# Two dense layers: token-major products with 512 moving columns over half of k, in place of 256 columns over all of k

### Which function is being tuned?

```python
for l in range(DEPTH):                                   # DEPTH = 2
    (aq, ak, av, bq, bk, bv, br, blr, cb, cc, ch, gate) = jnp.split(x @ w_in, IN_OFFSETS, axis=-1)   # bv, br
    y_a = swa_sink_attention(aq, ak, av, sink, pos_bias)
    o = gla_chunk_state(bq * GLA_DK ** -0.5, bk, bv, log_a)
    y_b = jax.nn.silu(br) * (o * lax.rsqrt(jnp.mean(o * o, -1, keepdims=True) + LN_EPS) * gla_gain)
    y_c = cb * causal_depthwise_conv(cc * ch, conv_w)
    merged = sum(sigmoid(gate + b_merge)[:, :, i] * (y @ w_branch[i]) for i, y in enumerate((y_a, y_b, y_c)))
    x = layer_norm(alpha * x + merged @ w_out, ln1_g[l], ln1_b[l])                                   # w_out
    q = x @ w_q
    k, v = jnp.split(mem @ w_kv, 2)                                                                  # v
    o = softmax(q @ k.T * X_HEAD_DIM ** -0.5) @ v                                                    # 4 heads
    x = layer_norm(alpha * x + o @ w_o, ln2_g[l], ln2_b[l])                                          # w_o
    x = layer_norm(alpha * x + (swiglu(x) if l == 0 else moe_swiglu(x)), ln3_g[l], ln3_b[l])
```

### What was edited?

The value and gate projections of the gated linear attention (`bv`, `br`), the output projection (`out`), and the values and the output projection of cross attention (`xv`, `xw`) use a new form. A unit holds 512 output columns over half of k (512 rows). Two units make one product of 512 columns, one bank for each token tile, and TensorE issues 24 matmuls of 512 columns for a unit. Banks are taken with the first unit of the pair. In `out` and `xw` the first halves of k of both column halves come first, then the second halves. The evictions wait for the second unit of the pair and take one bank at a time; the residual is added in two halves of 512 columns with two tiles each, and the norm's statistics come in two groups rather than four. 32 units, 16 in each layer, change form. Number and size of the units stay.

```diff
@@ -116,16 +116,16 @@
         p.unit((l, "lr"), floats=KD * P)
         p.unit((l, "q", 0))
         p.unit((l, "q", 1))
-        p.unit((l, "bv", 0))
+        p.unit((l, "bv", 0), n=2)
         for c in range(NC):
             p.step((l, "scores", c))
-        p.unit((l, "bv", 1))
+        p.unit((l, "bv", 1), n=0)
         p.step((l, "z"))
         p.unit((l, "bq"))
-        p.unit((l, "br", 0))
+        p.unit((l, "br", 0), n=2)
         p.step((l, "cum"))
         p.step((l, "end"))
-        p.unit((l, "br", 1))
+        p.unit((l, "br", 1), n=0)
...
@@ -149,14 +149,15 @@
                 p.unit((l, "branch", half, b), n=2)
         for n in range(4):
             p.step((l, "memT", n), rounded=True)
-        for n in range(4):
-            p.unit((l, "out", n))
+        for h in range(2):
+            for m in range(2):
+                p.unit((l, "out", m, h), n=0 if h else 2)
         for n in range(l, 4):
             p.unit((l, "xk", n))
         for i in range(4):
             p.step(("xT", l, 1, i), rounded=True)
-        p.unit((l, "xv", 0))
-        p.unit((l, "xv", 1))
+        p.unit((l, "xv", 0, 0), n=2)
+        p.unit((l, "xv", 0, 1), n=0)
         p.unit((l, "xq", 0))
         p.unit((l, "xq", 1))
...
         p.step((l, "xs", 0))
...
-        p.unit((l, "xv", 2))
+        p.unit((l, "xv", 1, 0), n=2)
         p.step((l, "xs", 3))
         p.step((l, "xp", 2))
         p.step((l, "xo", 1))
-        p.unit((l, "xv", 3))
+        p.unit((l, "xv", 1, 1), n=0)
         p.step((l, "xp", 3))
         p.step((l, "xo", 2))
         p.step((l, "xo", 3))
-        for n in range(4):
-            p.unit((l, "xw", n))
+        for h in range(2):
+            for m in range(2):
+                p.unit((l, "xw", m, h), n=0 if h else 2)
         if l == 0:
...
+        def half_rows(w, l, c0, half):
+            return w[l, 512 * half:512 * half + 512, c0:c0 + 512].rearrange("(k p) n -> p k n", p=P)
...
-                ready((l, "bv", 0))
+                ready((l, "bv", 1))
                 if l:
                     act.wait_ge(ln_pool, 3)
-                done(act.activation(bv[:, :, 0:256], pb((l, "bv", 0))[:, :], ACT.Copy), (l, "bv", 0))
-                ready((l, "bv", 1))
-                done(act.activation(bv[:, :, 256:512], pb((l, "bv", 1))[:, :], ACT.Copy), (l, "bv", 1))
+                for i in range(TT):
+                    done(act.activation(bv[:, i, :], pb((l, "bv", 0), i)[:, :], ACT.Copy), (l, "bv", 0), i)
...
-                def xattn_v(n):
-                    ready((l, "xv", n))
-                    done(act.activation(xv[:, :, 256 * n:256 * n + 256], pb((l, "xv", n))[:, :], ACT.Copy), (l, "xv", n))
+                def xattn_v(m):
+                    ready((l, "xv", m, 1))
+                    for i in range(TT):
+                        done(act.activation(xv[:, i, 512 * m:512 * m + 512], pb((l, "xv", m, 0), i)[:, :], ACT.Copy),
+                             (l, "xv", m, 0), i)
...
-            def add_residual(key, n, ahead=SPLIT):
-
-                ready(key, ahead)
-                dst = x[:, :, 256 * n:256 * n + 256]
-                done(dve.scalar_tensor_tensor(out=dst, in0=dst, scalar=ALPHA,
-                                              in1=pb(key)[:, :].rearrange("p (t n) -> p t n", t=TT),
-                                              op0=ALU.mult, op1=ALU.add), key)
-                b, m = dense.bank[key][0]
-                dve.wait_ge(drained[b], m + 1)
-                for i in range(TT):
-                    ins = dve.bn_stats(stats[:, i, n, :], x[:, i, 256 * n:256 * n + 256])
+            def add_residual(l, name, nth, ahead):
+
+                for m in range(2):
+                    key = (l, name, m, 0)
+                    cols = slice(512 * m, 512 * m + 512)
+                    rest_until(dense.before[(l, name, m, 1)] + (ahead if m else SPLIT))
+                    for i in range(TT):
+                        if i == 0:
+                            dve.wait_ge(tile_done, 2 * nth + m + 1)
+                        else:
+                            dve.wait_ge(*product((l, name, m, 1)))
+                        done(dve.scalar_tensor_tensor(out=x[:, i, cols], in0=x[:, i, cols], scalar=ALPHA,
+                                                      in1=pb(key, i)[:, :], op0=ALU.mult, op1=ALU.add), key, i)
+                        b, n = dense.bank[key][i]
+                        dve.wait_ge(drained[b], n + 1)
+                        ins = dve.bn_stats(stats[:, i, m, :], x[:, i, cols])
                 link(ins)
 
             for i in range(4):
@@ -1191,8 +1200,8 @@
...
-                for n in range(4):
-                    add_residual((l, "out", n), n)
-                layer_norm(3 * l, 4)
+                add_residual(l, "out", 2 * l, SPLIT)
...
-                for n in range(4):
-                    add_residual((l, "xw", n), n, ahead=1 if n == 3 else SPLIT)
-                layer_norm(3 * l + 1, 4)
+                add_residual(l, "xw", 2 * l + 1, 1)
...
+            def token_form_half(key, first, a_hi, a_lo, before_tile=None, first_tile=None):
+
+                half = key[-1]
+                hi, lo = (w.rearrange("p (k n) -> p k n", k=4) for w in begin(key))
+                for i in range(TT):
+                    dst = pb(first, i)[:, :]
+                    for k in range(4):
+                        kk = 4 * half + k
+                        toks = slice(P * i, P * i + P)
+                        if before_tile and i == 0 and k % 2 == 0:
+                            before_tile(kk // 2)
+                        last = product3(dst, a_hi[:, kk, toks], a_lo[:, kk, toks], hi[:, k, :], lo[:, k, :],
+                                        kk == 0, kk == KD - 1)
+                    if first_tile is not None and half and i == 0:
+                        last.then_inc(first_tile, 1)
+                last.then_inc(unit_done, 1)
+
...
-                for n in range(4):
-                    token_form((l, "out", n), merged_hi, merged_lo,
-                               (lambda k: pe.wait_ge(merged_ready, 4 * l + k + 1)) if n == 0 else None)
+                for h in range(2):
+                    for m in range(2):
+                        token_form_half((l, "out", m, h), (l, "out", m, 0), merged_hi, merged_lo,
+                                        (lambda k: pe.wait_ge(merged_ready, 4 * l + k + 1)) if m == 0 else None, tile_done)
...
-                for n in range(2):
-                    token_form((l, "xv", n), memT_hi, memT_lo)
+                for h in range(2):
+                    token_form_half((l, "xv", 0, h), (l, "xv", 0, 0), memT_hi, memT_lo)
...
-                    after((l, "xv", h))
+                    for i in range(TT):
+                        after((l, "xv", h // 2, 0), i)
...
-                for n in range(4):
-                    token_form((l, "xw", n), xoT_hi, xoT_lo, (lambda h: after((l, "xo", h))) if n == 0 else None)
+                for h in range(2):
+                    for m in range(2):
+                        token_form_half((l, "xw", m, h), (l, "xw", m, 0), xoT_hi, xoT_lo,
+                                        (lambda k: after((l, "xo", k))) if m == 0 else None, tile_done)
```

More of the change, by code:

```diff
@@ L434, in hybrid_layers @@
         ffn_done = sem("ffn_done")
+        tile_done = sem("tile_done")
         merged_ready = sem("merged_ready")
@@ L487, in source @@
                 return feature_tile(w_in, l, C_BK if name == "bk" else C_BQ)
-            cols = {"bv": C_BV, "br": C_BR, "cc": C_CC, "ch": C_CH, "cb": C_CB}
+            if name in ("bv", "br"):
+                return half_rows(w_in, l, C_BV if name == "bv" else C_BR, key[2])
+            cols = {"cc": C_CC, "ch": C_CH, "cb": C_CB}
             if name in cols:
@@ L500, in source @@
             if name == "out":
-                return feature_tile(t["w_out"], l, 256 * key[2])
-            if name in ("xk", "xv"):
-                return feature_tile(t["w_xkv"], l, 256 * key[2] + (D if name == "xv" else 0))
+                return half_rows(t["w_out"], l, 512 * key[2], key[3])
+            if name == "xv":
+                return half_rows(t["w_xkv"], l, D + 512 * key[2], key[3])
+            if name == "xk":
+                return feature_tile(t["w_xkv"], l, 256 * key[2])
             if name == "xq":
@@ L506, in source @@
             if name == "xw":
-                return feature_tile(t["w_xo"], l, 256 * key[2])
+                return half_rows(t["w_xo"], l, 512 * key[2], key[3])
             if name == "fg":
@@ L667, in layer_norm @@
                 if n % 3 == 1:
-                    pool.wait_ge(*product((n // 3, "xw", 3)))
+                    pool.wait_ge(*product((n // 3, "xw", 1, 1)))
                 load_gains(n)
@@ L800, in _ @@
                 act.activation(sk[:, :, :], sk[:, :, :], ACT.Exp).then_inc(expd, 1)
[L801 to L806, removed]
                 ready((l, "cum"))
@@ L811, in _ @@
```

(44 more changed lines are left out.)

### What does the profiler show before the change?

The page is one execution under the profiler, slowest core; times in us unless marked ns, Lnnn a source line. Parts: engine busy times, 40 slices in busy tenths (PEclk is TensorE's granted clock), DMA queues, the critical chain, the costliest instruction groups (busy, mean ns, idle before and its releaser), DMA issues.

```text
span 1995.9 us, 29370 instructions
## 1 busy us (share of the span) xinstructions
PE 1914.0 (96%) x11642; PEld 1712.8 (86%) x11642; DVE 1484.8 (74%) x1204; ACT 1130.7 (57%) x906; POOL 99.9 (5%) x70
## 2 busy tenths in 40 slices
PE   8999999899989999998799999999999999999996
PEld 7999999899879999987678888888888888888885
DVE  4785674655556855664798988889888899888896
ACT  4543444333336444443476776767767677676773
POOL 3000020200022000011200000000000000000001
PEclk9999999899999999999699999999999999999998
DMA  9655544355555475542499999999999999999992
GB/s 263 197 179 185 192 151 145 135 183 185 190 164 169 133 214 182 190 148 85 151 345 334 351 372 350 356 348 352 368 351 353 351 351 373 341 355 355 357 366 102
DMA packets 297578, 512.56 MB, mean 257 GB/s; under 512 B 25096, under 2 KB 142264, under 8 KB 297488
## 3 DMA queue, kind: packets, MB, share of 16 engines
q1 hardware_dynamic: 293888, 501.25, 72.7%
q0 software_dynamic: 3200, 9.83, 1.6%
q10 hardware_dynamic: 400, 0.20, 0.0%
HBM read 509.80 MB, written 1.44 MB: 256 GB/s over the span
## 4 chain that ended last, share of the span: by engine, by line
PE 86%; DVE 8%; issue 3%; ACT 2%; DMA 0%; PEld 0%; DVEq 0%; PEldq 0%; SPq 0%; ACTq 0%
PE bank L1565 27%; PE bank L1567 26%; PE bank L1566 26%; DVE w_lo L1362 2%; PE bank L1881 2%; ACT w_hi L915 1%; DVE xT_hi L1016 1%; PE bank L1934 1%; DVE acc L1497 1%; PE bank L1779 1%; PE bank L1800 1%; ACT w_hi L728 0%; PE bank L1625 0%; DMA x<-x 0%; DVE eh L1488 0%
## 5 line engine op out<-in xcount | busy, mean ns | idle before, releaser
L1362 DVE TENSOR_TENSOR w_lo<-raw,w_hi 128x2048 fp32r<-128x2048 f32 x288 | 654.1, 2296 | 83.5 <-ACT w_hi L915 81.8
L915 ACT ACTIVATE w_hi<-raw 128x2048 fp32r<-128x2048 f32 x288 | 550.6, 1917 | 98.7 <-PE bank L1567 98.6
L1000 DVE TENSOR_TENSOR w_lo<-raw,w_hi 128x2048 fp32r<-128x2048 f32 (+1 forms) x141 | 326.4, 2317 | 317.0 <-ACT w_hi L728 316.2
L728 ACT ACTIVATE w_hi<-raw 128x2048 fp32r<-128x2048 f32 (+1 forms) x141 | 268.2, 1904 | 470.5 <-PE bank L1567 453.2
L1565 PE MATMUL bank<-xT_hi,w_hi 128*128 128x256 f32 x1200 | 347.4, 289 | 18.7 <-DVE xT_lo L1017 18.5
L1565 PE MATMUL bank<-w_hi,xe_hi 128*128 128x512 f32 x896 | 355.8, 397 | 5.5 <-DVE w_lo L1362 4.6
L1567 PE MATMUL bank<-w_hi,xe_lo 128*128 128x512 f32 x896 | 350.1, 391 | 0.0
L1566 PE MATMUL bank<-w_lo,xe_hi 128*128 128x512 f32 x896 | 349.7, 390 | 0.0
L1566 PE MATMUL bank<-xT_lo,w_hi 128*128 128x256 f32 x1200 | 343.4, 286 | 0.0
L1567 PE MATMUL bank<-xT_hi,w_lo 128*128 128x256 f32 x1200 | 343.2, 286 | 0.0
L1565 PEld LDWEIGHTS bank<-xT_hi,w_hi 128*128 128x128 f32 x1200 | 234.1, 195 | 23.4 <-issue 15.9
(11 more groups left out here) (326 smaller groups left out, 2701.6 us busy)
## 6 DMA issues: line engine op xcount, KB each, us to landing
raw<-w_e_gu SPq DMA_DIRECT2D x192, 1024.0 KB, 7.4
raw<-w_e_d SPq DMA_DIRECT2D x96, 1024.0 KB, 7.4
raw<-w_in SPq DMA_DIRECT2D x50, 1024.0 KB, 5.3
raw_more<-w_e_gu SPq DMA_DIRECT2D x32, 1024.0 KB, 7.4
raw<-w_ff_gu SPq DMA_DIRECT2D x22, 1024.0 KB, 5.1
raw<-w_xkv SPq DMA_DIRECT2D x16, 1024.0 KB, 5.4
raw_more<-w_e_d SPq DMA_DIRECT2D x16, 1024.0 KB, 7.3
raw<-w_ff_d SPq DMA_DIRECT2D x11, 1024.0 KB, 4.8
```

The source lines that it names most:

```text
L728: act.activation(w_hi[:, u % SPLIT, 0:f], raw[:, u % RAW, 0:f], ACT.Copy).then_inc(hi_ready, 1)
L915: act.activation(w_hi[:, u % SPLIT, :], place, ACT.Copy).then_inc(hi_ready, 1)
L1000: dve.tensor_tensor(w_lo[:, u % SPLIT, 0:f], raw[:, u % RAW, 0:f], w_hi[:, u % SPLIT, 0:f].bitcast(F32), ALU.subtract).then_inc(lo_ready, 1)
L1362: dve.tensor_tensor(w_lo[:, u % SPLIT, :], expert_raw(i)[1], w_hi[:, u % SPLIT, :].bitcast(F32), ALU.subtract).then_inc(lo_ready, 1)
```

### How fast was the old version?

| | |
|---|---|
| time, median of 3 (lowest to highest) | 1997.38 us (1996.12 to 1997.67) |
| the profiled execution's own span | 1995.9 us |
| TensorE busy | 1914.0 us (96%) |
| VectorE busy | 1484.8 us (74%) |
| ScalarE busy | 1130.7 us (57%) |
| mean DMA rate over the span | 257 GB/s |
| 256-column matmuls with memT stationary (cross attention values), mean of one | 283 ns |
| 512-column matmuls with hT stationary (dense feed-forward), mean of one | 389 ns |
| layer 0: output projection; cross attention output | ends near 254 us; near 370.7 us |
| first to last of the dense layers | 0 to about 950 us, the experts after it |

### Faster or slower?

About level: a run takes 0.26% less time than it did.

The changed kernel takes 1992.55 us (1990.95 to 1993.48, ten runs) against 1997.38 us, a ratio of 0.9974 with a 95% interval of 0.9965 to 0.9983: 4.8 us less, where 7.4 were forecast. The profiled execution took 1991.54 us, and its span is 1989.7 us against 1995.9.

The account below looks back on a forecast made before the run. TensorE was taken to bound the two dense layers; 10.2 - 1.3 + 3.0 - 3.5 - 1.0 = 7.4 us saved, so 1990.0 us, range 1986.0 to 1995.0.

Parts of the forecast that it names:

- Fewer, wider matmuls: In 32 units of the dense layers: halving the matmuls saves 0.32 us a unit, 10.2 us in all.
- The part that hides: First two cross attention value units of each layer: what these four save comes back in the xT_lo wait, minus 1.3 us.
- Beginning the output projection with half of k: Output projection: the wait of 1.5 us a layer for the last merged_lo should vanish, plus 3.0 us.
- The later values: Third attention output now needs the value pair; one output of 1.7 us a layer is no longer hidden, minus 3.5 us.
- The wide residual halves: Before cross attention's norm, layer 0: they queue behind a weight split, 2.9 us later, 1.9 of it slack; minus 1.0 us.
- The strongest way to slower: Late VectorE holds banks the next unit needs; norm chains grow 3 to 4 us in four places, near 2002 us; slower 0.06.

### Why was the prediction right, and where it was off?

The main cause of the outcome: halving the number of matmuls in 32 weight units, with the same columns moved, gives 9.0 us. The new order of the output projection gives 3.5 more, and the later values at the third attention output take back 6.9, of which half is TensorE at half clock. The forecast of 1990.0 us, 7.4 faster, had the direction right and missed the size by 2.6 us.

- **Fewer, wider matmuls save 0.32 us a unit, 10.2 us in all, less 1.3 us that hide in the wait for xT_lo: right.** It was read from the ends of units, 5.76 and 5.44 us, and not from the printed 283 and 389 ns of one matmul, by which 768 pairs would have given 136 us (768 x 177 ns). With each wide matmul issued as two of 256 columns, and all else as changed, the kernel took 2001.59 us against 1992.55: 9.0 us for what the forecast put at 8.9. The part that hides showed too: the long wait for xT_lo behind the first value pair grew by 0.6 us in each layer.
- **Beginning the output projection with half of k removes a wait of 1.5 us a layer: right, and a little more.** The wait for the last merged tile went from 3.0 us to none. With narrow matmuls in the new order the projection took 23.11 us against 24.87: 1.76 us a layer. The printed idle time of 1.5 us starts at a matmul's end; from start to start the gap was 1.80 us where 0.12 is usual.
- **The later values cost 1.75 us a layer at the third attention output: the step that failed, by its size.** They cost 3.45 us in each layer, 6.9 in all and not 3.5. The later start was as forecast: with TensorE kept busy by eleven matmuls whose results were dropped, so that only the start stayed late, the stretch from the last transposes to the next unit was 1.77 us longer than before. The other 1.68 us came after the wait of 2.7 us: the granted clock fell to 0.50, and the sixteen matmuls of the two outputs took 5.0 us, 3.3 with TensorE kept busy. The forecast had a cost for the wait and none for what follows it, though the trace before shows the same thing behind the norms: a granted clock of 0.72 from 377 to 395 us and, from 391 to 393 us, matmuls 0.21 us apart where they are otherwise 0.12. The Trainium skill, in TensorE: Matmul & The Clock Gate, section "What's actually happening", says of the clock that "the default state is throttled, and activity releases the throttle". These traces agree: 2.7 us of standing still had the half clock behind it in both layers, while the fourth output's waits of 0.9 us before the change didn't.

Windows of the kernel before, behind cross attention's norm in layer 0 (length, busy times and instructions, granted clock, DMA):

```profile
377.00:395.00 18.00, 9.01 (x53) 8.30 (x52) 16.68 (x10) 7.84 (x11) 10.14 (x4) 0.72 0.04 11
391.00:393.00 2.00, 2.00 (x11) 2.00 (x11) 2.00 (x1) 0.00 (x0) 0.00 (x0) 0.50 0.00 0
```

- **What holds the values back is ScalarE's order, which the forecast didn't name.** It took the later start over from the fourth output and put it down to the eviction behind the last unit; the size came out, 1.77 us for 1.75. But ScalarE rounds the next unit's weights (1.9 us) before that eviction. With the copies moved ahead of the rounding the stretch fell from 8.31 to 5.28 us, and the kernel took 1988.32 us. With the second value pair alone back at 256 columns it fell to 4.86, as before the change, and the kernel took 1988.81 us. The two lie close together, so which is the better kernel stays open.
- **The wide residual halves queue behind a weight split in layer 0: 1.0 us forecast, 0.67 measured,** the transposes behind the norm against the end of the last unit. In layer 1, where no split is in the way, nothing was lost, as forecast.
- **The strongest way to slower,** norm chains longer by 3 to 4 us each in four places, didn't come. Behind the output projections the norm's transposes start as long after the last unit as before (23.04 us in layer 0, 17.3 in layer 1). In layer 0 the statistics before cross attention's norm end 2.6 us later than before, measured from the last unit's end, and most of that lies under the next unit.

The sum again with measured terms: 9.0 (width, the hidden part taken off) + 3.5 (order) - 6.9 (attention outputs) - 0.7 (norm) = 4.9 us, and 4.8 were measured, with 3.4 to 7.0 by the interval. The 9.0 is known to 2.7 us only, so that the two agree this closely is in part chance.

### What carries over to other kernels?

Cost a matmul by the distance between starts, or by how often a unit ends; printed lengths overlap, and here would have promised 136 us for 9.0. When units are paired over k, the result of the pair comes a unit later: look for the consumer that follows at once, and for what the evicting engine does before the eviction. A wait that is made longer is to be priced with the clock behind it: the wait itself cost 1.77 us a layer, the half clock after it another 1.68.

### What did the runs show of the hardware?

- TensorE's wait of 2.7 us for the values was followed by matmuls at half clock in both layers of both kernels that had it (the changed one, and the one that issues each wide matmul as two of 256 columns), and by none where 11 useless matmuls filled it. So work added to a waiting engine made each layer's stretch 1.68 us shorter. For the whole kernel the gain isn't clear of noise: 0.9964 of the time before against 0.9974, the intervals overlapping.
- Other waits of TensorE in these traces: behind 0.8 and 0.9 us in front of an attention output and behind 1.5 us for the last merged tile the clock stayed at full. One of 1.96 us for a weight split, in the kernel that copied the values first, had a granted clock of 0.50 behind it from 37.5 to 40.4 us, and the waits of 3.2 us and more at the norms had 0.50 behind them in every trace.
- The stretch around the same norm wait, with the same work, took 30.6 us with an average granted clock of 0.94 in the changed kernel's profile, and 31.4, 31.4 and 31.6 us with 0.89 in those of three kernels that differ from it elsewhere. A saving or a loss of under 1 us behind such a wait can't be told from one profile.
- The starts of matmuls with a new stationary operand each were 0.120 us apart with 256 columns and 0.2267 with 512 (5.76 / 48 and 5.44 / 24). 256 further columns cost 0.1067 us, which is 256 / 2.4 GHz, and each matmul some 13 ns beside its columns. Each came with a weight load of its own, and no run tells which of the two takes the 13 ns. The Trainium skill, in TensorE: Matmul & The Clock Gate, section "Wait — 56ns, not 53.3ns?", has a fixed cost of about 2.5 ns a matmul for bf16 back to back. Here it is five times that, and for these matmuls the measurement decides: 768 fewer of them at 13.3 ns are 10.2 us.
